# The square sums and the root of the first RMSNorm, tile by tile on TensorE, in a hybrid encoder layer

## What was changed

Four of the eight tiles of x are squared by ScalarE, four by VectorE. For each tile TensorE takes five products of 128 columns of squares by a column of ones, which add up in PSUM as one column for each 128 tokens. The root and the reciprocal are taken over 128x5, and five products with a broadcast column and the identity spread the roots over the partitions. Idle products stand between the sums. x is loaded in four parts, the small early inputs (now with the identity) by ScalarE's queue, and the constants and some later inputs after pieces a5 and a7 of the weights. In the loop over the tiles a modulation is made one tile ahead rather than two, and the high-by-high key products no longer wait for the low halves. ScalarE touches its root table before the gating rows are normed, and seven idle products take the place of nine in the later bridge.

```diff
@@ -49,14 +49,14 @@
 HALF = UNIT // 2
 
 
+ROOT_TILES = [P * n for n in range(TT)] + [COLS - P]
+
 MOD_W = 2 * P
 KV_W = 512
 F_W = KV_W + 3 * P
 
 ADA_W = 512
 BLOCKS = 4 * D // ADA_W
-
-IDLE, IDLE_W = 9, 256
 
 W_UNITS = 2 * (GROUPS - 1)
 G_S = KB
@@ -103,6 +103,10 @@
 STREAM += [("o", n) for n in range(GATE_O, O_UNITS)]
 PLACE = {piece: m for m, piece in enumerate(STREAM)}
 
+
+
+IDLE, FIRST_IDLE = (12, 0, 2, 0, 2, 0, 1, 0), 2
+BRIDGE, BRIDGE_W = 7, 256
 MORE = PLACE["o", GATE_O + 4]
 SLOTS = RAW + MORE_RAW
...
 STORE = {m: G for G in range(GROUPS - 1) for m in range(len(STREAM))
          if BEFORE[m] is not None and STREAM[BEFORE[m]] == ("ada", ada_of(G)[-1])}
 
-EARLY = dict(c=KB, norm_pre=KB, b_scale=KB, b_shift=KB)
-CONSTS = dict(ident=P, mask_le=P, mask_gt=P, heads=3 * HEADS, tok_mask=TT + 1, sinks=QH, cpar=32 * 8, fpar=FT * 6,
+EARLY = dict(ident=P, c=KB, norm_pre=KB, b_scale=KB, b_shift=KB)
+CONSTS = dict(mask_le=P, mask_gt=P, heads=3 * HEADS, tok_mask=TT + 1, sinks=QH, cpar=32 * 8, fpar=FT * 6,
               snorm=INNER // P, rot=(KT + 1) * 2 * ROT, fold=BLOCKS + 1, stack=HEADS, wdt=KB * HEADS)
 
 
...
@@ -179,6 +183,7 @@
         part = sb("part", [P, ADA_W])
 
         x_own = [c_pad[:].rearrange("p k c -> p (k c)"), part[:]]
+        tok_root = sb("tok_root", [P, len(ROOT_TILES)])
         gain1 = sb("gain1", [P, KB])
         shift1 = sb("shift1", [P, KB])
...
@@ -417,6 +422,7 @@
                 mm = own_rounds(pe, n, x, k, D * (k % 2), D // 4, banks, k == 0, k == of - 1)
             mm.then_inc(own_used, 1)
 
+        spread_roots = psum[:, 5:7, :].rearrange("p a c -> p (a c)")[:, 0:COLS]
 
         Y_ROOT = 2
...
@@ -459,17 +465,18 @@
         with nc.Block(no_gpsimd_drain=True) as block:
             @block.sync
             def _(sp):
-                sp.dma_start(early[:], i["early"]).then_inc(in_early, 16)
-                for n in range(2):
-                    sp.dma_start(x_win[:, 4 * n:4 * n + 4], i["x"][:, 4 * n:4 * n + 4]).then_inc(in_x[n], 16)
+                for n in range(KB // 2):
+                    sp.dma_start(x_win[:, 2 * n:2 * n + 2], i["x"][:, 2 * n:2 * n + 2]).then_inc(in_x[n], 16)
                 for m in range(PLACE["o", GATE_O + 3] + SLOTS):
                     load_piece(sp, m)
                     if STREAM[m] == ("a", 0):
                         sp.dma_start(col_mask[:], i["col_mask"]).then_inc(in_mask, 16)
-                    if STREAM[m] == ("f", 1):
+                    if STREAM[m] == ("a", 5):
                         sp.dma_start(consts[:], i["consts"]).then_inc(in_const, 16)
-                    if STREAM[m] == ("f", 2):
+                    if STREAM[m] == ("a", 7):
                         sp.wait_ge(const_set, 2)
+                        sp.wait_ge(turned, 1)
+                        sp.wait_ge(a_used, 2)
                         sp.dma_start(mod[0:BLOCKS], i["b_rows"]).then_inc(in_mod, 16)
                         sp.dma_start(key_mask, i["key_mask"]).then_inc(in_unseen, 16)
                         sp.dma_start(kv_ctx, i["kv_ctx"]).then_inc(in_kv, 16)
...
@@ -567,18 +574,18 @@
 
             @block.scalar
             def _(act):
+                act.dma_start(early[:], i["early"]).then_inc(in_early, 16)
                 act.wait_ge(in_early, 16)
                 act.activation(c_th[:], c_in, ACT.Tanh, scale=0.5).then_inc(c_tanh, 1)
                 act.wait_ge(const_set, 4)
                 act.activation(rs[:, GROUPS + 3:GROUPS + 4], eps_c[:], ACT.Sqrt)
-                for t in range(KB):
-                    act.wait_ge(in_x[t // 4], 16)
+                for t in range(0, KB, 2):
+                    act.wait_ge(in_x[t // 2], 16)
                     if t >= 2:
-                        act.wait_ge(sq_added, max(t - 2, 1))
-                    act.activation(sq[t % 2][:], x_win[:, t, :], ACT.Square).then_inc(squared, 1)
-                act.wait_ge(sq_summed, 1)
-                act.activation(rstd[:].rearrange("p (a b) -> p a b", a=2), psum[:, 0:2, 0:COLS // 2], ACT.Sqrt, bias=eps_c[:],
-                               scale=1.0 / D).then_inc(rooted, 1)
+                        act.wait_ge(sq_summed, t - 1)
+                    act.activation(sq[0][:], x_win[:, t, :], ACT.Square).then_inc(squared, 1)
+                act.wait_ge(sq_summed, KB)
+                act.activation(tok_root[:], psum[:, 0, 0:len(ROOT_TILES)], ACT.Sqrt, bias=eps_c[:], scale=1.0 / D).then_inc(rooted, 1)
 
                 def copy_rows(t):
                     act.wait_ge(a_used, t + 1)
...
@@ -602,14 +609,14 @@
                 act.wait_ge(in_mask, 16)
                 shift(0)
                 split_hi(act, 0)
-                copy_rows(1)
                 high(0)
-                for t in range(KB - 1):
-                    if t + 2 < KB:
-                        copy_rows(t + 2)
-                    shift(t + 1)
-                    split_hi(act, t + 1)
-                    high(t + 1)
+                act.wait_ge(first_scaled, 1)
+                act.activation(rstd[:], spread_roots, ACT.Copy).then_inc(rstd_kept, 1)
+                for t in range(1, KB):
+                    copy_rows(t)
+                    split_hi(act, t)
+                    shift(t)
+                    high(t)
 
                 act.wait_ge(in_const, 16)
                 act.activation(ident_r[:], ident, ACT.Copy)
...
@@ -785,6 +792,7 @@
                     act.activation(sig[OQ * (c + 1):OQ * (c + 2), 1536:], psum[0:OQ, LO_BANKS[c], :], ACT.Tanh,
                                    scale=0.5).then_inc(gates_read, 1)
 
+                act.activation(rs[:, GROUPS + 3:GROUPS + 4], eps_c[:], ACT.Sqrt)
                 act.wait_ge(mod_normed, 1)
                 act.activation(pick_r[:], fold[:, 0:BLOCKS], ACT.Copy)
                 act.activation(mod_hi[:], mod[:], ACT.Copy).then_inc(mod_normed, 1)
...
@@ -893,11 +901,11 @@
                 dve.wait_ge(const_set, 1)
                 dve.tensor_scalar(c_pad[:, :, 31], c_th[:], 0.5, None, ALU.mult).then_inc(c_ready, 1)
                 link(dve, dve.tensor_scalar(b_scale, b_scale, 1.0, None, ALU.add))
-                for t in range(1, KB):
-                    dve.wait_ge(squared, t + 1)
-                    if t >= 2:
-                        dve.wait_ge(sq_added, t - 1)
-                    dve.tensor_tensor(rstd[:], sq[0][:] if t == 1 else rstd[:], sq[t % 2][:], ALU.add).then_inc(sq_added, 1)
+                for t in range(1, KB, 2):
+                    dve.wait_ge(in_x[t // 2], 16)
+                    if t >= 3:
+                        dve.wait_ge(sq_summed, t - 1)
+                    dve.tensor_tensor(sq[1][:], x_win[:, t, :], x_win[:, t, :], ALU.mult).then_inc(odd_squared, 1)
 
                 def gain(t):
 
...
@@ -910,8 +918,17 @@
                 def moved(t):
 
                     dve.wait_ge(gain_ready, t + 1)
-                    link(dve, dve.scalar_tensor_tensor(out=x_win[:, t, :], in0=x_win[:, t, :], scalar=gain1[:, t:t + 1],
-                                                       in1=rstd[:], op0=ALU.mult, op1=ALU.mult))
+                    if t == 0:
+                        dve.wait_ge(root_spread, 1)
+                    else:
+                        dve.wait_ge(rstd_kept, 1)
+                    ins = dve.scalar_tensor_tensor(out=x_win[:, t, :], in0=x_win[:, t, :], scalar=gain1[:, t:t + 1],
+                                                   in1=spread_roots if t == 0 else rstd[:], op0=ALU.mult, op1=ALU.mult)
+                    if t == 0:
+                        ins.then_inc(first_scaled, 1)
+                        dve.wait_ge(first_scaled, 1)
+                    else:
+                        link(dve, ins)
                     dve.wait_ge(shift_masked, t + 1)
                     dve.tensor_tensor(x_win[:, t, :], x_win[:, t, :], h_t[t % 2][:], ALU.add).then_inc(h_moved, 1)
 
...
@@ -921,18 +938,12 @@
                     dve.tensor_tensor(hp_lo[:, t, :], x_win[:, t, :], hp_hi[:, t, :].bitcast(F32), ALU.subtract).then_inc(h_lo, 1)
 
                 dve.wait_ge(rooted, 1)
-                link(dve, dve.reciprocal(rstd[:], rstd[:]))
-                gain(0)
-                moved(0)
-                split_lo(dve, 0)
-                low(0)
-                gain(1)
-                for t in range(KB - 1):
-                    moved(t + 1)
-                    split_lo(dve, t + 1)
-                    low(t + 1)
-                    if t + 2 < KB:
-                        gain(t + 2)
+                dve.reciprocal(tok_root[:], tok_root[:]).then_inc(root_ready, 1)
+                for t in range(KB):
+                    gain(t)
+                    moved(t)
+                    split_lo(dve, t)
+                    low(t)
 
                 dve.wait_ge(in_const, 16)
                 dve.tensor_scalar(cpar[:, :, 0:TAPS + 1], cpar[:, :, 0:TAPS + 1], 0.5, None, ALU.mult).then_inc(halved, 1)
...
@@ -1323,15 +1334,22 @@
                                        start=True, stop=True)
                     mm.then_inc(turned, 1)
 
```

(100 more changed lines are left out.)

## The program it belongs to

```python
def rmsnorm(x, g):
    xf = x.astype(jnp.float32)
    y = xf * lax.rsqrt(jnp.mean(xf * xf, axis=-1, keepdims=True) + NORM_EPS)
    return (y * g.astype(jnp.float32)).astype(x.dtype)

mod = jax.nn.silu(c) @ p['w_ada'] + p['b_ada']
sh1, sc1, g1, sh2, sc2, g2 = jnp.split(mod[:, None, :], 6, axis=-1)
hn = rmsnorm(x, p['norm_mix_pre']) * (1 + sc1) + sh1
proj = hn @ p['w_in']          # z, xBC, dt, q, k, v, gates
...                            # SSD scan, windowed attention, merged
x = x + g1 * rmsnorm(merged @ p['w_out'], p['norm_mix_post'])
hn = rmsnorm(x, p['norm_ffn_pre']) * (1 + sc2) + sh2
...                            # gated feed-forward with a short convolution
```

## The kernel as it stood

| what | before |
|---|---|
| time, median of 2 runs | 496.57 us (496.34 to 496.8) |
| the profiled execution: its time, its span | 496.73 us, 495.0 us |
| spans of the 8 cores | 493.9 to 495.0 us |
| PE busy | 466.9 us (94%) |
| DVE busy, ACT busy | 265.0 us (54%), 197.7 us (40%) |
| chain that ended last | PE 91%, DVE 4%, ACT 2%, DMA 2% |
| wait of PE for the sum of squares (L1351 on DVE L900) | 17.7 us |
| DMA, 34 to 68 us | 337 GB/s, share 1.01 |
| DMA, 68 to 80 us; 80 to 100 us | 297 GB/s, share 0.87; 314 GB/s, share 0.97 |

### Profiler output for the unedited kernel

How to read it: one execution, slowest core, us unless ns; L and a number is a source line. 1 busy time by engine, 2 the same in 40 slices (tenths; PEclk the granted TensorE clock), 3 DMA queues, 4 the chain that set the end, 5 groups by cost and what they waited for, 6 DMA issues and landing times.

```text
span 495.0 us, 9680 instructions; the slowest of 8 cores (493.9 to 495.0 us)
## 1 busy us (share of the span) xinstructions
PE 466.9 (94%) x4050; PEld 284.0 (57%) x4050; DVE 265.0 (54%) x535; ACT 197.7 (40%) x413; POOL 41.7 (8%) x54
## 2 busy tenths in 40 slices
PE   0589999999999999999999999999999999999994
PEld 0257773243868687877778785435655733334562
DVE  0665557617887778786878866323202501245323
ACT  3344456234564554545454535025121411223221
POOL 1011111100102020201111111000000000000000
PEclk9999999999999999999999999999999999999998
DMA  8999998999915354453528284999999999999940
GB/s 211 334 336 332 334 339 294 307 348 281 313 30 189 109 162 154 125 194 116 205 86 275 87 273 141 311 339 342 342 319 340 327 344 342 302 330 332 333 169 28
DMA packets 21451, 124.62 MB, mean 252 GB/s; under 512 B 2808, under 2 KB 5240, under 8 KB 8608
## 3 DMA queue, kind: packets, MB, share of 16 engines
q1 hardware_dynamic: 21408, 124.00, 76.3%
HBM read 122.28 MB, written 1.71 MB: 251 GB/s over the span
## 4 chain that ended last, share of the span: by engine, by line
PE 91%; DVE 4%; ACT 2%; DMA 2%; issue 0%; DVEq 0%; SPq 0%; ACTq 0%
PE psum L404 38%; PE psum L393 8%; PE psum L395 8%; PE psum L394 8%; PE psum L1447 3%; PE psum L1480 3%; PE psum L1463 2%; DMA x_win<-in_x 2%; PE psum L1332 1%; PE psum L1313 1%; PE psum L1489 1%; PE psum L1499 1%; PE psum L1342 1%; PE psum L1333 1%; PE psum L1334 1%; PE psum L1658 1%
## 5 line engine op out<-in xcount | busy, mean ns | idle before, releaser
L393 PE MATMUL psum<-hp_hi,w_hi 128*128 128x512 f32 x168 | 66.7, 397 | 0.0
L395 PE MATMUL psum<-hp_hi,w_lo 128*128 128x512 f32 x168 | 65.6, 390 | 0.0
L394 PE MATMUL psum<-hp_lo,w_hi 128*128 128x512 f32 x168 | 65.5, 390 | 0.0
L964 DVE SCALAR_TENSOR_TENSOR cv<-raw_c,consts,cv 128x512 f32<-128x512 f32 x72 | 62.2, 864 | 2.6
L404 PE MATMUL psum<-raw_w,own 128*32 128x512 f32 x480 | 53.6, 594 | 0.0
L404 PE MATMUL psum<-raw_w,hn 128*32 128x512 f32 (+1 forms) x384 | 39.8, 567 | 0.0
L393 PEld LDWEIGHTS psum<-hp_hi,w_hi 128*128 128x128 f32 x168 | 31.6, 188 | 6.7 <-issue 0.8
L395 PEld LDWEIGHTS psum<-hp_hi,w_lo 128*128 128x128 f32 x168 | 31.5, 188 | 6.7
L394 PEld LDWEIGHTS psum<-hp_lo,w_hi 128*128 128x128 f32 x168 | 31.6, 188 | 6.0
L375 DVE TENSOR_TENSOR w_lo<-raw_w,w_hi 128x1024 fp32r<-128x1024 f32 (+1 forms) x29 | 34.3, 1184 | 0.1
L404 PEld LDWEIGHTS psum<-raw_w,own 128*32 128x32 f32 x480 | 14.7, 110 | 31.7 <-issue 31.4
(11 more groups left out here) (275 smaller groups left out, 772.4 us busy)
## 6 DMA issues: line engine op xcount, KB each, us to landing
raw_w<-in_o SPq DMA_DIRECT2D x51, 1024.0 KB, 18.0
raw_w<-in_ada SPq DMA_DIRECT2D x16, 1024.0 KB, 10.3
raw_more<-in_o SPq DMA_DIRECT2D x16, 1024.0 KB, 20.8
raw_w<-in_a SPq DMA_DIRECT2D x8, 1024.0 KB, 21.6
raw_w<-in_w SPq DMA_DIRECT2D x7, 1024.0 KB, 6.2
raw_w<-in_f SPq DMA_DIRECT2D x4, 896.0 KB, 21.3
raw_w<-in_w SPq DMA_DIRECT2D x7, 512.0 KB, 7.1
raw_more<-in_o SPq DMA_DIRECT2D x4, 768.0 KB, 17.9
```

The lines of the kernel that those rows point to most:

```text
L393: pe.matmul(bank(p), wh, hp_hi[:, k, 0:WIN], start=k == 0, stop=False)
L394: pe.matmul(bank(p), wh, hp_lo[:, k, 0:WIN], start=False, stop=False)
L395: mm = pe.matmul(bank(p), wl, hp_hi[:, k, 0:WIN], start=False, stop=k == KB - 1)
L964: ins = dve.scalar_tensor_tensor(out=out, in0=raw[:, k:k + WIN], scalar=cpar[:, t, k:k + 1], in1=out, op0=ALU.mult, op1=ALU.add)
```

## Expected

The front was taken to bound the kernel, with TensorE nearly idle until the gains. From 496.6 us, 7.4 us for the front and 1.2 for the table load came off, 0.4 for DMA went on: 488.4 us, range 485.3 to 492.5.

## Measured

The edit cost 1.4% of the run time.

The changed kernel takes 503.68 us (median of 7 runs) against 496.67 us (median of 6 runs beside them): a ratio of 1.0138, 95% interval 1.0125 to 1.0151. It is 7.0 us slower.

What follows compares the result with a forecast made beforehand.

Steps and rivals of the forecast that it cites:

- time won or lost in the front moves the end by as much: From the key products on, TensorE is the whole chain, so time won before them should move the end equally.
- nearly idle until the gains start: Front: TensorE was said to be nearly idle until 24.56 us, with key products beginning at 29.68 us.
- idle products bring TensorE to its full pace: Front, ahead of the square sums: a condition for sums at an estimated 1 us a tile of x.
- the sums end near 17 us at full pace: Front: five products a tile, estimated at 1 us, end near 17 us; gains then start near 19.8 us, 4.8 us earlier.
- the listed terms: Sums to gains: root and reciprocal about 0.5 us, first modulation 1.07, spreading the root about 1.2, turning rows 0.4.
- From gain to first keys: Front: first key products wait only for the high half, 2.9 us after the gain rather than 5.1, saving 2.2 us.
- the rest of the front then gains 0.4 us more: Behind the first keys: tile 0's products save some 1.5 us, while one modulation of 1.07 us is only moved behind.
- the pace of tile 0: Front: if TensorE is already at full pace in tile 0's products, they save some 1.5 us more.
- Table load off the output root: Behind the front: a 1.28 us table load leaves the chain of the output root, taken as 1.2 us gained.
- Half pace through the sums: Rival in the front: sums over 2 us a tile, 17 us in all, time 498 us; no chance of its own given.

## Review

### Why the prediction was wrong

The main cause of the measured 7.0 us is the fall of TensorE's clock during the one-column sums. When the sums moved 64 columns instead of one, and nothing else of the kernel was changed, the granted clock stayed at 1.00 and the dt projection, the first products behind the eight tiles, started 9.5 us earlier on the same core and chip (70.7 instead of 80.2 us).

The account on core 6 of the first chip, by the start of that projection (72.8 us before, 80.7 us after). The 70.5 and 70.6 us are from runs on another chip:

| part | how it was measured | us |
|---|---|---|
| new order of the loop and x in four loads | the change with the old sums and root: 70.5 us | -2.3 |
| new sums and small root, clock held | the 64-column sums against that: 70.6 us | +0.1 |
| the clock at half from about 13 to 36 us | one column against 64 columns: 80.7 us | +10.1 |
| from the projection to the output root | 315.7 us against 315.3 us; cause not followed | +0.4 |
| at the output root | 4.49 us against 5.44 us | -0.95 |

They add up to 7.35 us, and the span of core 6 grew by 7.4. Against a run with the old front on its own chip, the first row is -2.0 us; the third row is +9.5 us where both kernels ran on one chip.

Point by point:

- **That time won or lost in the front moves the end by as much: right for this loss, not shown for a gain.** TensorE is the chain from the first keys on, and 7.9 us lost ahead of the dt projection became 7.4 us on that core. But TensorE was not "nearly idle until the gains start": on core 6 before it stood idle for 17.5 us and was then busy for 5.8 of the next 6.9 us. And with 64 columns the dt projection came 2.2 us earlier than in the kernel before, yet the kernel took only 0.1 and 0.4% less than that one on two other chips (ratios 0.9988 and 0.9959, the first not clear of noise).
- **That idle products bring TensorE to its full pace, and the sums then run at it: this step failed.** The idle products did bring it there, and the first pair of tiles was summed in 2.29 us. But the pace had to hold through all the sums. In the second pair the granted clock fell to 0.50, the 1.2 GHz level, with TensorE at work without a pause, and the other pairs took up to 4.26 us. Modulation, spread of the roots and idle products behind them ran at half pace as well.
- **That the sums end near 17 us at full pace: wrong by 3 us.** A tile does take the estimated 1 us (1.09 us from one to the next, with 64 columns at full clock), but the idle products were put at nothing in the sum. TensorE takes its work in order: seventeen idle products, 9.4 us of its queue from 1.9 us on, and 8.7 us of sums end at 20.1 us even at full clock. The arrival of x no longer counts. So the gains would have come at 22.83 us, not 19.8 us, the same as with the old adds and the 3.75 us reciprocal, with the same new loads. From the end of the sums to the gains 2.8 us were forecast and 2.8 measured; the listed terms add up to 3.2 us one after another, but the root overlaps the modulation.
- **From gain to first keys 2.9 us rather than 5.1: right.** 2.78 us were measured (32.13 to 34.91 us).
- **That the rest of the front then gains 0.4 us more (1.5 us by the pace of tile 0, less one modulation of 1.07 us moved behind): wrong by 2 us.** From the first keys to the dt projection core 6 took 43.3 us before and 44.9 us with the clock held. Before, three modulations stood ahead of the first keys, and now one does, so two and not one are moved behind them. With the clock held the front thus gains 2.2 us in all, where 7.4 was forecast, and the kernel would still have missed the range of 485.3 to 492.5 us: the two ratios measured with 64 columns give an estimate of 494.6 to 496.1 us.
- **Table load off the output root, 1.2 us: nearly right.** 0.95 us was measured.
- **Chances.** Half pace through the sums was named as the strongest way to a slower kernel, with 498 us and the gains no earlier than before. Its price per tile, over 2 us, was right, but the gains came 7.7 us later than before. What was left out were the 10.9 us of idle products ahead of and between the sums, and the other work at half pace behind them. The result, 1.4% slower, lies within the 2% that was given 0.74; the fault is in the range, which ended at 492.5 us and so left out even the 498 us of the rival, although the forecast rested on a state of the clock that no trace had shown.

The Trainium skill, "TensorE: Matmul & The Clock Gate", Part 1 on the HAM clock gate, says that the array's clock has two levels, 1.2 and 2.4 GHz, that the lower one is the default, and that recent activity of the engine releases it. The trace of the sums agrees on the levels: the same twenty records take 2.29 and 4.26 us. In the cases that the Trainium skill describes on that page under "HAM oscillation" and "A second HAM failure mode", the clock falls again while TensorE waits for data or idles briefly between groups of products. Here the profile shows it busy 4.00 of 4.00 us while the mean granted clock is 0.57, so a TensorE that is never idle in the rows is no proof that its clock stays up.

### What to carry to other kernels

Judge work meant to keep TensorE fast by the granted clock through the whole stretch, not by its busy share: a row of products that load 128x128 weights and move one column can be "busy" and lose the clock. Where such products can't be avoided, moving more columns through the same weights is nearly free (2.34 against 2.29 us for twenty records of 64 columns and of one) and here kept the clock. Compare a run that wins time early with its own kernel at more than one place: a clock that falls later can take it back (318.3 against 315.7 us from the dt projection to the output root). Count idle products as work in TensorE's queue: without them the one-column kernel had its dt projection at 77.6 us instead of 80.2 to 80.7 us, and a shorter root on another engine is worth nothing if the sums in front of it come that much later.

### What the runs showed of the hardware that was not expected

- The one-column sums neither held nor raised the pace. With no idle products in front, eight tiles of them took 17.19 us, 2.15 us each, from first to last at half pace.
- In that run the granted clock reads 1.00 in the sums although they go at half pace, and so it does in the kernel before, whose 512-column products stood 0.43 us apart up to 33 us. Where the records have not yet shown a fall, the distance of like products tells the pace and the granted clock doesn't.
- The clock came back at different times on cores that ran the same program, near 31 us on four of them and near 36 us on the other four: their dt projections start at 79.5 us (core 1) and 80.7 us (core 6), and the spans differ by as much (500.5 and 501.8 us).
- Far behind the front the granted clock takes a third value. With 64 columns, core 6 reads 0.81 from 342 to 354 us with TensorE busy throughout; with the old sums on the same chip it reads 1.00 there, and so it does in the kernel before and in the changed one on the first chip. From the dt projection to the output root this cost 2.6 us. Its cause was not followed.
